# RWKV steps of a diffusion trunk: the last step's tail and the next step's front issued half a level earlier between the levels of the inverse, and the key transposes issued behind the transfer products

## The chip, the cores and the metric

The program runs on one core of one Trainium2 chip. The time is device time of one execution in microseconds (us); lower is better. TensorE (PE in the rows) does the matmuls and transposes into PSUM, VectorE (DVE) and ScalarE (ACT) the elementwise work and the evictions, GpSimd (POOL) a share of the masking and products, SyncE (SP) issues the DMAs of the layer shown here. Each engine works through its own instructions in the order in which they were issued and meets the others only at semaphores.

## What is computed

A trunk of four layers (attention, RWKV, windowed attention, attention, each followed by an MLP) over 128 context and 256 latent tokens of width 1024. The change lies in the RWKV layer alone. Its core, for each of 16 heads of width 64 and in both directions of time, is

```python
def step(s, inp):
    rt, wt, kt, vt, at, bt = inp
    sa = jnp.einsum('bhvk,bhk->bhv', s, at)
    s = s * wt[:, :, None, :] + sa[..., None] * bt[:, :, None, :] + vt[..., None] * kt[:, :, None, :]
    return s, jnp.einsum('bhvk,bhk->bhv', s, rt)
```

scanned over the tokens. Around it stand, before the scan, the decay `w` and the rate `a` (each a low-rank product, a bias and a sigmoid), a normalised key `kk`, and `b = kk * a`; after it, a group norm over each head, a bonus `sum(r * k * r_k) * v`, and a gate from another low-rank product. All of these are per channel or per head.

## The kernel before

The layer works on 128 channels, two heads, at a time: KT = 8 **steps** j = 0 to 7. The 384 tokens are cut into 6 chunks of 64. Inside a chunk the recurrence becomes products of 64x64 blocks and the inverse of a triangular block, both directions (z = 0, 1) side by side. Each engine runs, in turn for every j, a **main** generator of step j and woven into it a **side** generator that holds the **tail** of step t = j-1 (group norm, bonus, gate) and the **front** of step n = j+1 (sigmoids, scan of the decays, normalised key, the blocks that the inverse starts from).

Main of a step: five levels of the inverse. A level is, per direction, 12 block products (L1922, "X" here), a copy of the result by ScalarE (L2120), 24 block products, 12 at the last level (L1937, L1941), and additions by VectorE (L2268, whose end the next level's X waits for, and L2269). Then the inverse is applied (L1952, copied by L2126), the transfer products follow (L1962, with additions L2275, L2278), the local states (L1978, L1981), a walk along the chunks (L2001) and the output (L2012 to L2023), after which ScalarE takes the sum y (L2035), with which the next main begins.

Side, tail of t: mean and bonus sums by TensorE (L1798, L1800), `yc` and `yb` by VectorE (L2178, L2182), gate product (L1803), square by ScalarE (L2049), variance product (L1807), logarithm and exponential (L2052, L2053), four VectorE operations (L2185 to L2191). Side, front of n: two low-rank products for the decay (`pe_lora`, both L1779), their sigmoids on ScalarE (L2061), two more products for the rate and their sigmoids, turning the state (L1830) and the key's norm (L1834), scans (L2203), L2208 and L2212, exponentials (L2082 to L2086), the key's root (L2090, L2091), L2215, then per direction L2218, L2220, L2223, L2227. From these TensorE makes the starting products (L1860, needed by L2235 and L2243), the lower blocks (L1870), and turns the keys by transposes (L1877; copied by L2095, L2097; read by L1885). L2250 and L2253 finish the block from which L1893 and L1899 prepare the next inverse.

Where a side piece stands among the main pieces is set by hand: both generators yield a number, and `weave` issues the side pieces whose number is not above that of the next main piece. A level spans 4.2 on this scale:

```python
def level_at(lev, z, second):
    return LEVEL * (lev - 1) + (1.8 if second else 0.0) + 0.9 * z
APPLY_AT, TRANSFER_AT, LOCAL_AT, WALK_AT, OUT_AT = (22.0, 23.2), (25.0, 26.2), (28.5, 29.5), (32.0, 34.0, 36.0), 38.0
```

The numbers are no times; an engine waits only at its semaphores. SyncE's queue is in order too: in the main of step j it stores the final state of step t = j-1 and then loads for n = j+1 the state and the three low-rank weights, into the half of `lora_w` that step t used, so that these loads wait for t's gate product (L1803). The call in which n is loaded is

```python
for j in range(KT):
    store_step(sp, j)          # waits fin_ready of step j
    if j + 2 < KT:
        load_step(sp, j + 2)   # state, then: if j >= 2: sp.wait_ge(sem("gate"), j - 1); lora_w (l_in)
```

L1696 is the load of the state and L1702 that of the three weights (in_rwkv_w, in_rwkv_a, in_rwkv_g, in this order). `l_in` counts their landing; the front's first product waits for all three.

The front of step 0 is woven in the same way between the last projections of the layer (L1747), and the tail of step 7 stands alone behind its main.

Of the kernel before, what the change touches and what calls it, by code (L numbers as in the profile page):

```python
# [112 lines left out]
def build(nc, I, O):  # L113

    ctx = ExitStack()
    with ctx:
# [1459 lines left out]
        def rwkv(layer, following, room):  # L1576
# [204 lines left out]
            def pe_side(pe, t, n):  # L1781
                if t:
                    G = t.G
                    yield 0.0
                    t.wait("s_new0", 5)
                    t.wait("s_new1", 5)
                    for z in range(2):
                        for hh in range(2):
                            r = head_half(hh)
                            mm = nc.tensor.matmul(psum[r, G + 2, 384 + CH * z:384 + CH * z + CH], SA[r, z, 4], K["ident64"][r],  # L1790
                                                  start=True, stop=True)
                    t.inc("fin_turned", mm)
                    for i in range(TT):
                        mm = nc.tensor.transpose(bank(G + 3, TT, P)[:, i], v_all[:, i, t.j * P:(t.j + 1) * P], K["ident"])
                    t.inc("v_turned", mm)
                    yield 1.0
                    t.wait("y_sum", 1)
                    t.inc("mean", nc.tensor.matmul(bank(G, TOK), K["blocks"], yT, start=True, stop=True))  # L1798
                    t.wait("bonus_in", 1)
                    t.inc("bonus_sum", nc.tensor.matmul(bank(G + 1, TOK), K["blocks"], t.b["bonus"], start=True, stop=True))  # L1800
                    yield 2.5
                    t.wait("v_taken", 1)
                    t.inc("gate", nc.tensor.matmul(bank(G + 3, TOK), lora_w[:, t.j % 2, 2], mids[:, 2], start=True, stop=True))  # L1803
                    yield 5.0
                    t.wait("fin_ready", 1)
                    t.wait("yc_sq", 1)
                    t.inc("var", nc.tensor.matmul(bank(G + 2, TOK), K["blocks"], sq2, start=True, stop=True))  # L1807
                if n:
                    G, b = n.G, n.b
                    yield 6.5  # L1810
                    n.wait("l_in", 48)
# [5 lines left out]
                    pe_lora(n, 1, G + 1)  # L1817
                    yield 10.0
                    if t:
# [3 lines left out]
                    pe_lora(n, 3, G)  # L1823
                    yield 11.0
                    n.wait("raw", 3)
# [11 lines left out]
                    for z in range(2):  # L1837
# [34 lines left out]
                        n.inc("low", mm)  # L1872
                        yield 26.0 + 8 * z
                        n.wait("mc_ready", z + 1)
# [153 lines left out]
            def act_side(act, t, n):  # L2028
                if t:
# [13 lines left out]
                    if t.j:  # L2043
                        act.wait_ge(sem("state_out"), t.j * 32)
                    t.inc("fin_ready", nc.scalar.activation(stage_out.rearrange("p z c -> p (z c)"),
                                                            psum[:, G + 2, 384:384 + 2 * CH], ACT.Copy))
                    yield 4.0
                    t.wait("yc", 1)
                    t.inc("yc_sq", nc.scalar.activation(sq2, tmp, ACT.Square))  # L2049
                    yield 6.0  # L2050
                    t.wait("var", 1)
                    t.link("gn_log", nc.scalar.activation(sq2, bank(G + 2, TOK), ACT.Ln, scale=1.0 / HD, bias=K["gn_eps"]))  # L2052
                    t.inc("gn_std", nc.scalar.activation(sq2, sq2, ACT.Exp, scale=-0.5))  # L2053
                if n:
# [8 lines left out]

                    yield 8.0
                    gate_of(0)
                    gate_of(1)
                    yield 9.5
                    if t:
                        t.wait("yb", 1)
                    n.inc("kk_sq", nc.scalar.activation(sq, k_all[:, n.j], ACT.Square, scale=step_vec(V_KK, n.j)))  # L2070
                    yield 11.0
                    gate_of(2)
# [6 lines left out]
                    for z in range(2):  # L2079
                        yield 12.5 + 2.5 * z  # L2080
                        n.wait("scan", z + 1)
                        n.inc("powers", nc.scalar.activation(pp[:, z, :, 1 - z:CH + 1 - z], own(cum[:, z]), ACT.Exp,  # L2082
                                                             scale=-DECAY))
                        n.inc("powers", nc.scalar.activation(pi[:, z], cum[:, z], ACT.Exp, scale=DECAY))
                        end = CH - 1 if z == 0 else 0
                        n.inc("ends", nc.scalar.activation(b["ends"][:, z], own(cum[:, z])[:, :, end], ACT.Exp, scale=-DECAY))  # L2086
                        if z == 0:
                            yield 14.0
# [41 lines left out]
            def pool_side(pool, t, n):  # L2130
                if n:
                    b = n.b
                    yield 13.5
                    for z in range(2):
# [5 lines left out]
                    for z in range(2):  # L2140
                        yield 16.0 + z
# [3 lines left out]
                    yield 18.5  # L2145
                    n.wait("kd_sum", 1)
# [21 lines left out]
            def dve_side(dve, t, n):  # L2168
                if t:
# [4 lines left out]

                    yield 2.5
                    t.wait("mean", 1)
# [5 lines left out]
                    t.inc("yb", nc.vector.tensor_tensor(yT, bank(G + 1, TOK), vT, ALU.mult))  # L2182
                    yield 7.5
# [3 lines left out]
                    yield 8.5  # L2187
                    t.wait("yb", 1)
# [3 lines left out]
                if n:  # L2192
# [6 lines left out]
                    for z in range(2):  # L2199
                        yield 10.0 + z  # L2200
# [4 lines left out]
                    yield 12.0  # L2205
# [4 lines left out]
                    yield 13.0  # L2210
                    n.wait("kk_sum", 1)
                    n.inc("kk_max", nc.vector.tensor_scalar(inv, bank(G + 1, TOK), 1e-24, None, ALU.max))  # L2212
                    yield 15.5
                    n.wait("kk_std", 1)
                    link(nc.vector.scalar_tensor_tensor(kn, k_all[:, j], step_vec(V_KK, j), inv, ALU.mult, ALU.mult))  # L2215
                    for z in range(2):
                        yield 16.5 + 2 * z
# [3 lines left out]
                        yield 17.5 + 2 * z  # L2221
                        before = pp[:, z, :, 0:CH] if z == 0 else pp[:, z, :, 1:CH + 1]
# [283 lines left out]
```

## Time and profile before

| | us |
|---|---|
| median of 3 runs | 2709.53 (2705.73 to 2713.18) |
| the profiled execution | 2707.18 |
| its span in the trace | 2705.4 |
| TensorE busy | 2478.0 (92%) |
| VectorE busy | 1113.1 (41%) |
| ScalarE busy | 880.6 (33%) |
| GpSimd busy | 313.6 (12%) |

The shares are averages over four layers; the RWKV steps take the stretch from 848 to 1249 us of the span and have other shares than the rest. They are read from the timeline of each engine (instructions in order of time, with the idle time ahead of each and what ended it). The matmul ends in a trace are modelled, and a 32-bit matmul shows as two records.

### The profile page before, as it was taken

Reading aid. Unit: us, or ns where it says so; the run is one execution under the profiler, and the core shown is the slowest. Engines: PE = TensorE matmul, PEld = TensorE weight load, DVE = VectorE, ACT = ScalarE, POOL = GpSimd, SP = SyncE. Lnnn points to the kernel's source line nnn. Section 1 sums busy time; section 2 is a strip of 40 time slices with the busy share of each in tenths; the row PEclk is TensorE's granted clock in tenths of the full one; section 3 lists DMA queues with packets and bytes.
Section 4 is the critical chain, followed back from the end, with each engine's and each line's share of the span. In section 5 each row is a group of like instructions: output and inputs, shape, how many; then the busy total and the mean of one; then the engine's idle time right before and its main releaser. Section 6 shows DMA issues by size and latency. Waiting matters only on the chain. (4 is left out here: it accounts for less than half of the span.)

```text
span 2705.4 us, 51674 instructions
## 1 busy us (share of the span) xinstructions
PE 2478.0 (92%) x21864; PEld 1988.5 (74%) x21864; DVE 1113.1 (41%) x2087; ACT 880.6 (33%) x1611; POOL 313.6 (12%) x307
## 2 busy tenths in 40 slices
PE   4998889999898888888899999989999999789999
PEld 2566569998576777776699985448999767459999
DVE  2124344332504657653434334534333321734443
ACT  1224433332212444341333223523333232623332
POOL 0000020100003334330210100002111000011111
PEclk7999989999899999999899999998999999989999
DMA  8651156565221000001565641126666323024441
GB/s 275 202 171 63 33 177 195 189 197 157 59 94 53 8 13 8 8 10 34 172 201 186 194 152 47 51 64 201 202 193 195 109 79 108 1 78 126 128 131 60
DMA packets 310246, 312.75 MB, mean 116 GB/s; under 512 B 14306, under 2 KB 308012, under 8 KB 309932
## 3 DMA queue, kind: packets, MB, share of 16 engines
q1 hardware_dynamic: 302784, 304.09, 35.4%
q10 hardware_dynamic: 7276, 5.95, 0.7%
q8 instruction: 145, 2.38, 0.4%
q14 instruction: 41, 0.34, 0.0%
HBM read 305.55 MB, written 4.46 MB: 115 GB/s over the span
## 5 line engine op out<-in xcount | busy, mean ns | idle before, releaser
L633 PE MATMUL psum<-parts 128*128 128x384 f32 x6144 | 1118.0, 340 | 42.2 <-POOL parts L715 42.2
L633 PEld LDWEIGHTS psum<-parts 128*128 128x128 f32 x6144 | 1074.7, 190 | 89.3 <-issue 45.0
L729 DVE TENSOR_TENSOR parts<-slab,parts 128x2048 fp32r<-128x2048 f32 x128 | 293.4, 2292 | 208.5 <-ACT parts L675 208.5
L675 ACT ACTIVATE parts<-slab 128x2048 fp32r<-128x2048 f32 x128 | 244.8, 1912 | 374.7 <-PE psum L633 368.4
L438 DVE SCALAR_TENSOR_TENSOR xT<-psum,mod,xT 128x128 f32<-128x128 f32 x320 | 118.0, 412 | 431.8 <-PE psum L633 280.8
L721 POOL TENSOR_TENSOR parts<-room_mlp,parts 128x384 fp32r<-128x384 f32 x128 | 130.0, 1015 | 878.9 <-DVE room_mlp L739 878.9
L850 PE MATMUL psum<-hT,slab 128*128 128x384 f32 x512 | 177.5, 502 | 8.8 <-DVE hT L420 8.8
L739 DVE TENSOR_TENSOR room_mlp<-hT 128x384 f32<-128x384 f32 x128 | 71.4, 558 | 246.6 <-ACT hT L680 246.6
L680 ACT ACTIVATE hT<-psum 128x384 f32<-128x384 f32 x128 | 63.0, 492 | 327.7 <-PE psum L633 327.7
L850 PEld LDWEIGHTS psum<-hT,slab 128*128 128x128 f32 x512 | 98.5, 195 | 78.8 <-issue 18.3
L715 POOL TENSOR_TENSOR parts<-hT,parts 128x384 fp32r<-128x384 f32 x32 | 31.8, 1000 | 1032.7 <-ACT parts L706 1032.7
L376 ACT ACTIVATE hT<-xT 128x384 f32<-128x384 f32 x56 | 29.3, 523 | 188.6 <-DVE xT L438 182.8
L898 DVE SCALAR_TENSOR_TENSOR room<-room,small 128x384 f32<-128x384 f32 x32 | 19.8, 618 | 165.7 <-ACT room L888 165.6
L916 PE MATMUL psum<-slab,hT 128*128 128x256 f32 x384 | 84.1, 382 | 0.0
L782 PE MATMUL psum<-room,slab 128*128 128x384 f32 x256 | 83.9, 486 | 0.0
L1922 PE MATMUL psum<-room 64*64 64x64 f32 x1920 | 72.1, 223 | 12.7 <-DVE room L2268 9.6
L916 PEld LDWEIGHTS psum<-slab,hT 128*128 128x128 f32 x384 | 73.8, 192 | 10.3
L2164 POOL TENSOR_TENSOR room<-room,const 128x384 f32<-128x384 f32 x64 | 66.0, 1047 | 126.5 <-PE psum L1922 126.5
L1922 PEld LDWEIGHTS psum<-room 64*64 64x64 f32 x1920 | 63.1, 137 | 22.8 <-DVE room L2268 16.0
L2268 DVE TENSOR_TENSOR room<-psum,room 128x384 f32<-128x384 f32 x64 | 35.2, 550 | 107.5 <-PE psum L1941 107.0
L1100 DVE TENSOR_REDUCE room<-psum 128x1 f32<-128x384 f32 (+1 forms) x96 | 40.3, 461 | 93.0 <-PE psum L1067 92.8
L268 PE MATMUL psum<-ada_slab,cond_pad 128*32 128x256 f32 x1152 | 77.1, 385 | 0.0
(268 smaller groups left out, 3114.4 us busy)
## 6 DMA issues: line engine op xcount, KB each, us to landing
slab<-in_mlp_w SPq DMA_DIRECT2D x128, 1024.0 KB, 5.4
ada_slab<-in_ada_w SPq DMA_DIRECT2D x96, 1024.0 KB, 7.7
slab<-in_da_wqkv SPq DMA_DIRECT2D x24, 1024.0 KB, 5.2
slab<-in_rwkv_wrkv SPq DMA_DIRECT2D x12, 1024.0 KB, 5.4
slab<-in_da_wo SPq DMA_DIRECT2D x8, 1024.0 KB, 5.3
slab<-in_swa_wqkv SPq DMA_DIRECT2D x6, 1024.0 KB, 5.1
slab<-in_rwkv_wo SPq DMA_DIRECT2D x4, 1024.0 KB, 5.4
slab<-in_swa_wo SPq DMA_DIRECT2D x4, 1024.0 KB, 5.3
```

Source lines behind the costliest of these rows:

```text
L268: mm = nc.tensor.matmul(psum[strip:strip + STRIP, 6, 0:SLAB], cond_pad[:, k, CONDAT - 2 * s:CONDAT - 2 * s + STRIP], ada_slab[:, s % ADA_S ...
L438: ins = nc.vector.scalar_tensor_tensor(x, acc[:, t], gate, x, ALU.mult, ALU.add)
L633: mm = nc.tensor.matmul(out, x(a), y(b), start=first and n == 0, stop=last and n == 2)
L675: nc.scalar.activation(w[:, r % 2, 0], slab[:, g % SLOTS], ACT.Copy).then_inc(sem("hi_ready"), 1)
L721: nc.gpsimd.tensor_tensor(hid[:, 1, n], square[:, n % 4], hid[:, 0, n].bitcast(F32), ALU.subtract)\
L729: nc.vector.tensor_tensor(w[:, r % 2, 1], slab[:, (start + r) % SLOTS], w[:, r % 2, 0].bitcast(F32), ALU.subtract).then_inc(split_ready, 1)
L739: nc.vector.tensor_tensor(square[:, n % 4], hT[:, n], hT[:, n], ALU.mult)\
L782: return nc.tensor.matmul(bank(WIDE[g % 4], TOK), slab[:, (start + u) % SLOTS, k, j * P:(j + 1) * P], src[:, k], start=k == 0, stop=k == K ...
L850: mm = nc.tensor.matmul(bank(n % 2, TOK), slab[:, (start + n // 2) % SLOTS, k, at:at + P], hT[:, k], start=k == 0, stop=k == KT - 1)
L916: mm = nc.tensor.matmul(bank(g % 2, SLAB), hT[:, k, t * P:(t + 1) * P], slab[:, (start + u) % SLOTS, k], start=k == 0, stop=k == KT - 1)
L1922: mm = nc.tensor.matmul(psum[head_half(1 - q_), G + 2 * z, i * CH:(i + 1) * CH], mask_at(st.j, lev)[q, z, i], T[q, z, i], start=True, stop ...
L2164: st.inc("lm_ready", nc.gpsimd.tensor_tensor(mask_at(st.j, lev)[:, z], LA[:, z], over(levels[:, z, lev - 1], 6), ALU.mult))
```

## The change

No operation is added, removed or altered. Twenty-four pieces of the four side generators get other numbers: nearly the whole tail from `yc` on and nearly the whole front up to L2223 go down by 1.5 to 2.4, about half of a level's 4.2. The transposes of the keys of direction 0 go from 26 up to 27, past the second transfer product at 26.2; those of direction 1 stay at 34. SyncE's order and the main generators stay as they are. Three of the changed numbers:

```diff
-                    yield 5.0
+                    yield 3.0
                     t.wait("fin_ready", 1)
                     t.wait("yc_sq", 1)
                     t.inc("var", nc.tensor.matmul(bank(G + 2, TOK), K["blocks"], sq2, start=True, stop=True))
                 if n:
                     G, b = n.G, n.b
-                    yield 6.5
+                    yield 4.2
                     n.wait("l_in", 48)
...
-                        yield 26.0 + 8 * z
+                        yield (27.0, 34.0)[z]
                         n.wait("mc_ready", z + 1)
```

TensorE in the main of a step with tail and front, behind the second product of level 1, before. The rows left out are level 2's product of direction 0; L1807 is the variance, L1779 the front's first two low-rank products.

```order
L1922 MATMUL psum<-room 64x64 [waits lm_ready,t_new]
L1922 MATMUL psum<-room 64x64 x11
L1807 MATMUL psum<-room,const 128x384 [waits yc_sq,fin_ready]
L1922 MATMUL psum<-room 64x64 [waits lm_ready,t_new]
L1922 MATMUL psum<-room 64x64 x11
...
L1779 MATMUL psum<-room 128x384 [waits yc,l_in]
L1779 MATMUL psum<-room 128x384 [waits yb]
```

The same place now:

```order
L1807 MATMUL psum<-room,const 128x384 [waits yc_sq,fin_ready]
L1779 MATMUL psum<-room 128x384 [waits yc,l_in]
L1779 MATMUL psum<-room 128x384 [waits yb]
L1922 MATMUL psum<-room 64x64 [waits lm_ready,t_new]
L1922 MATMUL psum<-room 64x64 x11
L1922 MATMUL psum<-room 64x64 [waits lm_ready,t_new]
L1922 MATMUL psum<-room 64x64 x11
```

Both low-rank products have moved from behind level 2's first product to ahead of level 2's X, with the variance; all of level 2 now stands behind their wait for `l_in`. In the same way the next two low-rank products, which wait for the first sigmoid (`raw`), have moved from behind level 3's X to ahead of it, and L1830 and L1834, which wait for the third sigmoid, to between level 3's two X.

VectorE from the normalised key (L2215) on, before; the pairs L2268 and L2269 ahead of it are level 4 of directions 0 and 1.

```order
L2268 TENSOR_TENSOR room_1<-psum,room_1 128x384 [waits inv_ready,inv_done]
L2269 TENSOR_TENSOR room_1<-psum,room_1 128x384
L2268 TENSOR_TENSOR room_1<-psum,room_1 128x384 [waits inv_ready,inv_done]
L2269 TENSOR_TENSOR room_1<-psum,room_1 128x384
L2215 SCALAR_TENSOR_TENSOR room_1<-hT,vecs,room_1 128x384 [waits kk_std]
L2218 TENSOR_TENSOR room_1<-room_1 128x384 [waits fstep]
L2220 TENSOR_TENSOR room_1<-room_1 128x384 [waits powers,fstep]
L2223 SCALAR_TENSOR_TENSOR room_1<-room_1 128x6x64
L2227 TENSOR_TENSOR room_1<-room_1 128x384 [waits kd_sum,kd_ready]
```

The same place now:

```order
L2215 SCALAR_TENSOR_TENSOR room_1<-hT,vecs,room_1 128x384 [waits kk_std]
L2218 TENSOR_TENSOR room_1<-room_1 128x384 [waits fstep]
L2220 TENSOR_TENSOR room_1<-room_1 128x384 [waits powers,fstep]
L2268 TENSOR_TENSOR room_1<-psum,room_1 128x384 [waits inv_ready,inv_done]
L2269 TENSOR_TENSOR room_1<-psum,room_1 128x384
L2223 SCALAR_TENSOR_TENSOR room_1<-room_1 128x6x64
L2227 TENSOR_TENSOR room_1<-room_1 128x384 [waits kd_sum,kd_ready]
L2268 TENSOR_TENSOR room_1<-psum,room_1 128x384 [waits inv_ready,inv_done]
L2269 TENSOR_TENSOR room_1<-psum,room_1 128x384
```

Three front operations now stand ahead of level 4's additions of direction 0, and five ahead of those of direction 1.

TensorE at the transfer products (L1962, two directions) and the key transposes of direction 0 (L1877), before:

```order
L1870 MATMUL psum<-room 64x64 [waits lb_ready]
L1870 MATMUL psum<-room 64x64 x11
L1962 MATMUL psum<-room,ada_slab 64x128 [waits taw_in]
L1962 MATMUL psum<-room,ada_slab 64x128 x11
L1877 MATMUL psum<-const,room 128x128 [waits mc_ready]
L1877 MATMUL psum<-const,room 128x128 x5
L1962 MATMUL psum<-room,ada_slab 64x128 [waits taw_in]
L1962 MATMUL psum<-room,ada_slab 64x128 x11
```

The same place now:

```order
L1870 MATMUL psum<-room 64x64 [waits lb_ready]
L1870 MATMUL psum<-room 64x64 x11
L1962 MATMUL psum<-room,ada_slab 64x128 [waits taw_in]
L1962 MATMUL psum<-room,ada_slab 64x128 x11
L1962 MATMUL psum<-room,ada_slab 64x128 [waits taw_in]
L1962 MATMUL psum<-room,ada_slab 64x128 x11
L1877 MATMUL psum<-const,room 128x128 [waits mc_ready]
L1877 MATMUL psum<-const,room 128x128 x5
```

The transposes have moved from between the two transfer products to behind both.

## Rows read from the trace of the kernel before

**Rows 1.** Timeline of ScalarE, the step's first row: start, duration, operation [idle before <-releaser].

```profile
899.16 0.49 ACT L2035 ACTIVATE room<-psum 128x384 f32<-128x384 f32 x1 [2.40 <-PE psum L2023]
949.75 0.49 ACT L2035 ACTIVATE room<-psum 128x384 f32<-128x384 f32 x1 [2.40 <-PE psum L2023]
```

**Rows 2.** Timeline of VectorE in step 1.

```profile
903.84 0.56 DVE L2268 TENSOR_TENSOR room<-psum,room 128x384 f32<-128x384 f32 x1 [9.00 <-PE psum L1941]
...
908.63 0.56 DVE L2268 TENSOR_TENSOR room<-psum,room 128x384 f32<-128x384 f32 x1 [1.68 <-PE psum L1941]
...
921.42 0.94 DVE L2215 SCALAR_TENSOR_TENSOR room<-hT,vecs,room 128x384 f32<-128x384 f32 x1
...
924.67 1.34 DVE L2223 SCALAR_TENSOR_TENSOR room<-room 128x384 f32<-128x384 f32 x1
925.94 0.54 DVE L2227 TENSOR_TENSOR room<-room 128x384 f32<-128x384 f32 x1
```

**Rows 3.** Timeline of TensorE in step 1.

```profile
903.70 0.91 PE L1803 MATMUL psum<-room 128*128 128x384 f32 x2
...
905.29 0.86 PE L1922 MATMUL psum<-room 64*64 64x64 f32 x24
906.09 0.91 PE L1807 MATMUL psum<-room,const 128*128 128x384 f32 x2
...
908.48 0.92 PE L1779 MATMUL psum<-room 64*128 64x384 f32 x4
...
926.38 1.54 PE L1860 MATMUL psum<-room 64*64 64x128 f32 x48 [2.29 <-DVE room L2223]
928.37 2.60 PE L1952 MATMUL psum<-ada_slab,room 64*64 64x128 f32 x42 [0.46 <-DVE room L2269]
...
932.24 0.88 PE L1877 MATMUL psum<-const,room 128*128 128x128 f32 x6
933.04 0.89 PE L1962 MATMUL psum<-room,ada_slab 64*64 64x128 f32 x24
...
936.20 0.88 PE L1893 MATMUL psum<-const,room 128*64 128x128 f32 x12 [0.78 <-DVE room L2253]
```

**Rows 4.** Timeline of ScalarE in step 1.

```profile
909.43 1.28 ACT L2061 ACT_TABLE_LOAD   x1
910.72 1.05 ACT L2061 ACTIVATE room<-psum,vecs 128x384 f32<-128x384 f32 x2
```

**Rows 5.** Timeline of SyncE: issue of the last low-rank weight, steps 0, 1 and 2.

```profile
850.75 0.43 SPq L1702 DMA_DIRECT2D room<-in_rwkv_g  x1
906.30 0.43 SPq L1702 DMA_DIRECT2D room<-in_rwkv_g  x1
956.03 0.43 SPq L1702 DMA_DIRECT2D room<-in_rwkv_g  x1
```

**Rows 6.** That tile's loads, 840 to 1210 us: from issue to landing.

```profile
DMA to landing us min/median/max: 1.9/2.0/4.6
```

**Rows 7.** Timeline of TensorE: gate of step 2, gate and first low-rank products of step 6.

```profile
954.23 0.91 PE L1803 MATMUL psum<-room 128*128 128x384 f32 x2
1159.58 0.91 PE L1803 MATMUL psum<-room 128*128 128x384 f32 x2
1164.77 0.92 PE L1779 MATMUL psum<-room 64*128 64x384 f32 x4 [0.34 <-DMA room<-in_rwkv_g]
```

**Rows 8.** Timeline of TensorE: front of step 0, then step 0's level 2.

```profile
798.84 0.92 PE L1779 MATMUL psum<-room 64*128 64x384 f32 x4 [0.67 <-ACT room L2061]
...
813.30 1.54 PE L1860 MATMUL psum<-room 64*64 64x128 f32 x48 [1.27 <-DVE room L2223]
...
855.14 1.00 PE L1922 MATMUL psum<-room 64*64 64x64 f32 x13 [2.47 <-issue]
```

**Rows 9.** Stretches of steps 1 and 2: length, busy per engine, PEclk, DMA, GB/s.

```profile
924.00:928.00 4.00, 1.63 (x52) 1.33 (x48) 3.96 (x6) 0.00 (x0) 3.41 (x3) 1.00 0.00 0
977.75:979.75 2.00, 2.00 (x40) 2.00 (x34) 1.97 (x6) 0.00 (x0) 0.30 (x1) 0.50 0.04 12
```

More of the change, by code:

```diff
@@ L1817, in pe_side @@
                     pe_lora(n, 1, G + 1)
-                    yield 10.0
+                    yield 7.6
                     if t:
@@ L1823, in pe_side @@
                     pe_lora(n, 3, G)
-                    yield 11.0
+                    yield 8.6
                     n.wait("raw", 3)
@@ L2046, in act_side @@
                                                             psum[:, G + 2, 384:384 + 2 * CH], ACT.Copy))
-                    yield 4.0
+                    yield 1.9
                     t.wait("yc", 1)
                     t.inc("yc_sq", nc.scalar.activation(sq2, tmp, ACT.Square))
-                    yield 6.0
+                    yield 4.0
                     t.wait("var", 1)
@@ L2062, in gate_of @@
                                                           bias=step_vec(v + i % 2, n.j)))
-                    yield 8.0
+                    yield 5.7
                     gate_of(0)
                     gate_of(1)
-                    yield 9.5
+                    yield 7.2
                     if t:
@@ L2070, in act_side @@
                     n.inc("kk_sq", nc.scalar.activation(sq, k_all[:, n.j], ACT.Square, scale=step_vec(V_KK, n.j)))
-                    yield 11.0
+                    yield 8.7
                     gate_of(2)
@@ L2079, in act_side @@
                     for z in range(2):
-                        yield 12.5 + 2.5 * z
+                        yield 10.2 + 2.5 * z
                         n.wait("scan", z + 1)
@@ L2087, in act_side @@
                         if z == 0:
-                            yield 14.0
+                            yield 11.7
                             n.wait("kk_max", 1)
@@ L2132, in pool_side @@
                     b = n.b
-                    yield 13.5
+                    yield 11.2
                     for z in range(2):
@@ L2140, in pool_side @@
                     for z in range(2):
-                        yield 16.0 + z
+                        yield 13.7 + z
                         n.wait("powers", 2 * z + 1)
@@ L2144, in pool_side @@
                                                                  pp[:, z, :, 1 - z:CH + 1 - z], ALU.mult))
-                    yield 18.5
+                    yield 16.2
                     n.wait("kd_sum", 1)
@@ L2173, in link @@
                         t.link("tstep", ins)
-                    yield 2.5
+                    yield 1.0
                     t.wait("mean", 1)
@@ L2182, in dve_side @@
                     t.inc("yb", nc.vector.tensor_tensor(yT, bank(G + 1, TOK), vT, ALU.mult))
-                    yield 7.5
+                    yield 5.2
                     t.wait("gn_std", 1)
@@ L2186, in dve_side @@
                     link(nc.vector.tensor_scalar(tmp, tmp, step_vec(V_LNW, j), step_vec(V_LNB, j), ALU.mult, ALU.add))
-                    yield 8.5
+                    yield 6.2
                     t.wait("yb", 1)
@@ L2199, in dve_side @@
                     for z in range(2):
-                        yield 10.0 + z
+                        yield 7.7 + z
                         n.wait("raw", z + 1)
@@ L2204, in dve_side @@
                                                                    ALU.mult, ALU.add))
-                    yield 12.0
+                    yield 9.7
                     for z in range(2):
@@ L2209, in dve_side @@
                                                             ALU.mult, ALU.add))
-                    yield 13.0
+                    yield 10.7
                     n.wait("kk_sum", 1)
                     n.inc("kk_max", nc.vector.tensor_scalar(inv, bank(G + 1, TOK), 1e-24, None, ALU.max))
-                    yield 15.5
+                    yield 13.2
                     n.wait("kk_std", 1)
@@ L2216, in dve_side @@
                     for z in range(2):
-                        yield 16.5 + 2 * z
+                        yield 14.2 + 2 * z
                         link(nc.vector.tensor_tensor(rate[:, z], rate[:, z], kn, ALU.mult))
@@ L2220, in dve_side @@
                         n.inc("bt_ready", nc.vector.tensor_tensor(rate[:, z], rate[:, z], pi[:, z], ALU.mult))
-                        yield 17.5 + 2 * z
+                        yield 15.2 + 2 * z
                         before = pp[:, z, :, 0:CH] if z == 0 else pp[:, z, :, 1:CH + 1]
```

## The prediction

> **What bounds the kernel now.** I read first the timeline of ScalarE for the rows that open each step: step 1 runs from 899.16 to 949.75, that is 50.59 us [rows 1]. The seven steps that also carry a front are the only place where the change acts, with the front of step 0 ahead of them; outside the RWKV layer nothing moves. The timeline of VectorE comes next. In step 1 it stands idle for 9.00 us ahead of level 1's first addition and 1.68 ahead of level 2's [rows 2]; from level 2's second addition (910.32) to the end of the masks (931.5) it works without a gap. TensorE waits for it: 2.29 us ahead of L1860, ended by L2223, then 0.46 ahead of L1952, and 0.78 ahead of L1893 [rows 3]. So in the middle of a step VectorE ends last, and behind it the chain L1860, L1952, L1962, L2275, L2253, L1893. Before 910 it is the other way round: VectorE waits for TensorE's level products.
>
> SyncE is the third queue to read, because the front's first products (L1779) wait for weights. The last of the three is issued at 906.30 in step 1 and 956.03 in step 2 [rows 5]; the loads of that tile take 1.9 to 4.6 us from issue to landing, 2.0 in the median [rows 6]. They are issued behind the gate product L1803, whose weights they overwrite.
>
> **The change part by part.** *Low-rank products ahead of level 2.* Counted from the start of the gate product, L1779 stands at 908.48 - 903.70 = 4.78 before [rows 3]. The last weight lands at 906.30 + 2.0 - 903.70 = 4.60 in step 1, at 956.03 + 1.9 - 954.23 = 3.70 in step 2, and at about 5.14 in step 6, where TensorE's start at 5.19 is what the landing released after a wait of 0.34 [rows 3, 5, 6, 7]. Read in the same way from gate, issue and landing, the six steps 1 to 6 give 4.60, 3.70, 4.67, 4.89, 5.10 and 5.12, 4.68 in the mean. So today these loads land just as they are needed. Now the products stand behind the variance alone: the gate's start, 1.59 to where level 2's X stood (905.29), then the variance in X's place for 0.91 less the overlap of records, say 0.85, together 2.44 [rows 3]. That the variance can run so early is not in doubt: its input `yc` now falls into the 9.00 us in which VectorE is idle [rows 2]. The weights do not come earlier, for the gate has not moved and SyncE's order has not either. TensorE therefore stands at L1779 for 4.68 - 2.44 = 2.24 us a step, between 1.26 (step 2) and 2.70 (step 6). Queued behind it are level 2's X for both directions, and for them wait ScalarE's copies, its table load and the sigmoids behind these, and all further levels. Six steps: 13.4 us; bounds 7.6 and 16.2. The cover that would make the wait free would be slack between level 2 and L1860; the next paragraph shows that the new order has none.
>
> *The order of the levels and the front, without that wait.* Until the end of level 2's products TensorE does the same instructions as before, so it gets there at the same time. Then it waits for the first sigmoid: ScalarE copies both X of level 2, loads a table for 1.28 and takes some 0.58 for the first of the two sigmoids [rows 4]; that leaves TensorE about 1.0 us idle, and the wait for the third sigmoid between level 3's X another 1.1. These two come for free: VectorE, which before did the tail ahead of level 3, has now done it, and finishes level 3 and L2212 at about 919.3, against 919.5. From there on the order costs. L2215 starts at about 919.6 (the key's root on ScalarE is ready then) instead of 921.42. L2215, L2218 and L2220 take 924.67 - 921.42 = 3.25; then come level 4's two additions of direction 0 (some 0.94), L2223 with 925.94 - 924.67 = 1.27, L2227 with some 0.47, and only then level 4's addition of direction 1, 0.53 [rows 2]. That is 926.05. Level 5's X of direction 1, its copy and its product need some 0.96 + 0.49 + 0.85 more, and L1860, which stands behind them on TensorE, starts at 928.35 instead of 926.38 [rows 3]. Its 48 records issue in some 1.34, so L1952 starts at 929.69 instead of 928.37: 1.32 later. Before, all of level 5 was over by then and only its additions were outstanding.
>
> *Key transposes.* They leave the place between the two transfer products; the slot is 933.04 - 932.24 = 0.80 [rows 3]. The second transfer product, its additions, L2250, L2253 and thus L1893 come earlier by it. The transposes themselves come 0.8 later; their copies by ScalarE then end about when TensorE is free for L1885, which costs nothing of that as I count it, but would cost up to 0.8 if the copies came later. Net of this and the paragraph before: 1.32 - 0.80, taken as 0.5 a step, 3.0 us in six; bounds -0.8 (the transposes help and the order costs nothing) and 1.3 (the reverse), -4.8 to 7.8.
>
> *Step 0's main.* Its front has no tail beside it, but the weights for step 1 are issued late there, at 850.75, and take the longest of all, 4.6: they land at 855.35 [rows 5, 6]. The products would be up at about 851.1 now. TensorE however stood still anyhow in that place, 2.47 us until 855.14, for nothing that the profile shows [rows 8]. So only the part of the front behind it is later: the two products, 0.9 to 1.7 by clock, and the two waits for sigmoids. I take 2.5, bounds 0 and 5.
>
> *Front of step 0 among the projections.* The first two low-rank products now stand one projection earlier, so their sigmoids are done when the next two are up: the wait of 0.67 goes, and the front is ready before L1860, so its 1.27 goes too [rows 8]. The stretch is bound by TensorE otherwise. -1.9 us; bounds -2.6 (a further wait of 0.66 goes) and 0.
>
> *Step 7* has a tail and no front, hence no wait for weights; its level 3 comes at the same time. 0.
>
> Sum: 13.4 + 3.0 + 2.5 - 1.9 = 17.0. Against the profiled execution of 2707.2 (span 2705.4) that is 2724.2. The median of the runs shown is 2.35 above that execution, so the forecast for the median is **2726.5**. All bounds at once give 0 to 29 us.
>
> **Rivals.** *The load is hidden (no difference).* If the weights were there when TensorE reaches L1779, the first term falls away and step 0's shrinks to about 0.5: 3.0 + 0.5 - 1.9, 2711. For it: two halves of `lora_w` exist, and the loads are small. Against it: the half is only free after the gate, and in step 6 TensorE waited 0.34 even 2.7 us further on [rows 7]. The Trainium skill (Trainium Kernel Development and Optimization, Best Practices) counsels double buffers so that loads run beside compute; by that rule this rival would hold, but the trace's 0.34 shows that these two halves do not hide the load even now.
>
> *VectorE stays the bound (faster).* If VectorE's row of work still decided when L1860 and L1952 start, the change would give back its wait of 1.68 [rows 2] in six steps and the 1.9 ahead of step 0: -12, 2697.5. It decides this way from the point where level 4's additions of direction 1 come early enough that level 5 is over before L2223 ends. Both the weights and the sigmoids would have to come some 2 us earlier than I read them. I see no row for that.
>
> *The clock (slower still).* In step 1 TensorE idled 2.29 us ahead of L1860 and the granted clock stayed at 1.00 through the stretch around it; in step 2 an idle time like it was followed by a stretch at 0.50, half of 2.4 GHz [rows 3, 9]. Step 2 took 52.0, 1.4 more than step 1. The steps of the kernel before lose 3.9 in this way over steps 2 to 6. The new order has an idle time at L1779 of the same size, and several shorter ones behind it, all on the chain that counts. If each of six steps loses 1.4 once, 8.4 - 3.9 = 4.5 come on top, 2731; if twice, 13, 2739.5. I put this case at 2734. The Trainium skill (TensorE: Matmul & The Clock Gate, HAM oscillation — how this bites in real kernels) says that waits between short bursts of matmuls drop the engine to half its clock again and again; step 2 agrees, step 1 does not.
>
> **How the numbers follow.** The forecast with its own spread (2718 to 2732) gets 0.65, the clock 0.17, the hidden load 0.12, VectorE as the bound 0.06. The range takes in the clock case and the lower bound of the wait: 2715 to 2738. About 0.3%, 8 us, is what a measurement of this kernel tells from no change. Slower by more: 0.82; within: 0.12; faster: 0.06.
>
> **What would show it.** Right: in the timeline of TensorE after, an idle time of 1.3 to 2.7 us ahead of the first L1779 of steps 1 to 6, ended by the DMA of in_rwkv_g; further ones of about 1 us ended by ScalarE's L2061; L1860 released by level 5's chain and no longer by L2223; steps of 53 to 54 us; L1877 behind both L1962, with L1893 closer behind L1952 than the 7.83 of before (936.20 - 928.37). Wrong: no wait ended by in_rwkv_g, or steps of 51 us in spite of it, which would mean slack that I did not find between level 2 and L1860.

## The result and the profile after

The changed kernel takes 2723.21 us in the median of five runs (2720.95 to 2724.66), beside 2712.43 for the kernel before, run beside it (2705.73 to 2715.82): ratio 1.0044, 95% interval 1.0032 to 1.0057. It is slower by 10.8 us, a little over the 0.3% that a measurement of this kernel can tell. The profiled executions differ by 13.8 us of span, 2719.2 against 2705.4; that of the kernel before, at 2707.2, lies 5.2 below the median of the runs beside it.

The timeline of ScalarE gives the step's first rows after (start, duration, operation, idle before), which answer to [rows 1]:

```profile
898.49 0.49 ACT L2035 ACTIVATE room<-psum 128x384 f32<-128x384 f32 x1 [2.40 <-PE psum L2023]
952.11 0.49 ACT L2035 ACTIVATE room<-psum 128x384 f32<-128x384 f32 x1 [2.40 <-PE psum L2023]
```

Step 1 takes 53.62 instead of 50.59. The timelines of TensorE and then of SyncE in step 1, which answer to [rows 3, 5], show why:

```profile
903.23 0.91 PE L1803 MATMUL psum<-room 128*128 128x384 f32 x2
904.94 0.91 PE L1807 MATMUL psum<-room,const 128*128 128x384 f32 x2
907.58 0.92 PE L1779 MATMUL psum<-room 64*128 64x384 f32 x4 [1.73 <-DMA room<-in_rwkv_g]
908.42 1.61 PE L1922 MATMUL psum<-room 64*64 64x64 f32 x48
912.62 0.92 PE L1779 MATMUL psum<-room 64*128 64x384 f32 x4 [1.05 <-ACT room L2061]
```

```profile
904.18 0.33 SPq L1702 DMA_DIRECT2D room<-in_rwkv_w  x1
904.55 1.00 SPq L1702 DMA_DIRECT2D room<-in_rwkv_a  x1
905.59 0.43 SPq L1702 DMA_DIRECT2D room<-in_rwkv_g  x1
```

The gate (L1803) and the loads behind it stand about where they stood; the products (L1779) have come up to them, are ready 2.62 after the gate's start, and wait 1.73 for the last load. The waits of TensorE over steps 1 to 6 (engine and line waited for, us in total, times, longest), two rows of the kernel before and then the four largest after:

```profile
PE psum L1860 <- DVE room L2223: 15.9, 6, 2.8
PE psum L1779 <- DMA room<-in_rwkv_g: 0.7, 2, 0.3
```

```profile
PE psum L1922 <- DVE room L2268: 16.3, 18, 1.4
PE psum L1779 <- DMA room<-in_rwkv_g: 10.4, 6, 2.4
PE psum L1830 <- ACT room L2061: 6.4, 6, 1.1
PE psum L1779 <- ACT room L2061: 5.2, 6, 1.1
```

L1860 is in no row of this view any more: level 5 releases it now, not L2223 as in [rows 3]. In place of its wait stand the two rows of the sigmoids (L2061) and a longer wait of the levels' X for L2268, which was 7.8 before. The six steps in windows of their own (length, busy time of each engine, PEclk, DMA share, GB/s), before and then after:

```profile
899.16:949.75 50.59, 43.50 (x1337) 36.52 (x1332) 33.02 (x62) 21.94 (x45) 18.76 (x17) 1.00 0.04 10
949.75:1001.75 52.00, 45.08 (x1337) 38.22 (x1331) 33.02 (x62) 21.81 (x45) 18.78 (x17) 0.97 0.04 10
1001.75:1052.91 51.16, 44.54 (x1337) 37.75 (x1332) 33.04 (x62) 21.82 (x45) 18.77 (x17) 0.97 0.04 10
1052.91:1104.14 51.23, 44.78 (x1337) 37.89 (x1331) 33.05 (x62) 21.80 (x44) 18.78 (x17) 0.97 0.04 10
1104.14:1155.09 50.95, 43.41 (x1337) 36.33 (x1331) 33.03 (x62) 21.93 (x44) 18.77 (x17) 1.00 0.04 10
1155.09:1206.58 51.49, 44.39 (x1337) 37.67 (x1331) 33.03 (x62) 21.92 (x45) 18.78 (x17) 0.97 0.04 10
sum 307.42, PE 265.70 PEld 224.38 DVE 198.19 ACT 131.21 POOL 112.65; mean PE 44.28 PEld 37.40 DVE 33.03 ACT 21.87 POOL 18.77
```

```profile
898.49:952.11 53.62, 44.64 (x1337) 37.53 (x1332) 31.99 (x62) 21.93 (x45) 18.55 (x17) 0.97 0.04 10
952.11:1004.05 51.94, 43.36 (x1336) 36.18 (x1331) 31.71 (x62) 21.92 (x45) 18.55 (x17) 1.00 0.04 10
1004.05:1057.81 53.76, 44.60 (x1337) 37.62 (x1332) 31.99 (x62) 21.93 (x45) 18.56 (x17) 0.97 0.04 10
1057.81:1109.85 52.04, 43.62 (x1336) 36.44 (x1331) 31.71 (x62) 21.92 (x44) 18.55 (x17) 1.00 0.04 10
1109.85:1165.83 55.98, 47.34 (x1336) 40.26 (x1331) 32.00 (x62) 21.94 (x45) 19.05 (x17) 0.91 0.04 9
1165.83:1220.33 54.50, 46.08 (x1337) 38.90 (x1331) 32.04 (x62) 21.93 (x44) 18.56 (x17) 0.94 0.04 9
sum 321.84, PE 269.62 PEld 226.93 DVE 191.46 ACT 131.56 POOL 111.82; mean PE 44.94 PEld 37.82 DVE 31.91 ACT 21.93 POOL 18.64
```

Take from each step its own wait for the load (1.73, 1.26, 2.01, 1.35, 2.43 and 1.60): 51.89, 50.68, 51.75, 50.69, 53.55 and 52.90 are left. In the kernel before, the steps at a mean clock of 1.00 took 50.59 and 50.95, those at 0.97 took 51.16 to 52.00. So at the same clock a step without its wait is as long as before, and what is left over stands in the last two steps, at 0.91 and 0.94. That splits the loss into a wait and a clock; the experiments test both.

### The profile page after: what moved, and what is told of

Its sections match the earlier page's. It is cut to its first block and busy times, and to the rows that moved or that the text cites. A ratio compares the mean times of both kernels' runs of the same rounds, so it can differ in the third digit from the quotient of the medians.

```text
span 2719.2 us, 51660 instructions
## 1 busy us (share of the span) xinstructions
PE 2478.7 (91%) x21864; PEld 1987.9 (73%) x21864; DVE 1107.5 (41%) x2087; ACT 881.0 (32%) x1611; POOL 312.3 (11%) x307
## 5 line engine op out<-in xcount | busy, mean ns | idle before, releaser
L1922 PE MATMUL psum<-room 64*64 64x64 f32 x1920 | 75.5, 232 | 21.1 <-DVE room L2268 21.1
L1922 PEld LDWEIGHTS psum<-room 64*64 64x64 f32 x1920 | 66.4, 144 | 38.2 <-DVE room L2268 24.9
L1941 PE MATMUL psum<-room,ada_slab 64*64 64x64 f32 x1920 | 77.2, 234 | 0.2
```

Of the source, the lines that this page charges most:

```text
L1922: mm = nc.tensor.matmul(psum[head_half(1 - q_), G + 2 * z, i * CH:(i + 1) * CH], mask_at(st.j, lev)[q, z, i], T[q, z, i], start=True, stop ...
L1941: mm = nc.tensor.matmul(psum[r, G + 2 * z + 1, i * CH:(i + 1) * CH], X[r, z, i], TTr[r, z, i], start=True, stop=True)
```

## Experiments

Theory A: the wait for the low-rank weights is the loss. Theory B: the new order of levels and front costs, and the wait lies in slack. In the table, "wait" is TensorE's wait for those loads over steps 1 to 6, "idle" and "busy" are TensorE's over the same steps.

| kernel | median us | ratio to before, 95% | wait | idle | busy | six steps |
|---|---|---|---|---|---|---|
| before | 2710.5 to 2712.4 | 1 | 0.7 | 41.72 | 265.70 | 307.42 |
| after | 2723.21 | 1.0044 (1.0032 to 1.0057) | 10.4 | 52.22 | 269.62 | 321.84 |
| after_again | 2720.87 | 1.0038 (1.0024 to 1.0052) | 9.9 | 53.11 | 266.09 | 319.20 |
| e1_products_back | 2707.80 | 0.9991 (0.9982 to 1.0000) | 0 | 38.35 | 266.21 | 304.56 |
| e2_weights_early | 2708.24 | 0.9995 (0.9986 to 1.0004) | 0 | 43.44 | 264.03 | 307.47 |
| e9_first_load_alone | 2712.61 | 1.0010 (1.0001 to 1.0019) | 5.8 | 48.17 | 264.98 | 313.15 |
| e11_six_loads | 2743.89 | 1.0123 (1.0107 to 1.0140) | 23.6 | 65.05 | 276.31 | 341.36 |
| e3_products_alone | 2721.84 | 1.0040 (1.0027 to 1.0054) | 8.5 | 50.01 | 267.81 | 317.82 |
| e4_keys_back | 2725.53 | 1.0053 (1.0039 to 1.0067) | 10.1 | 56.84 | 267.38 | 324.22 |
| e5_keys_only | 2707.70 | 0.9993 (0.9984 to 1.0002) | 0.3 | 36.24 | 270.54 | 306.78 |
| e8_before_weights_early | 2710.84 | 1.0001 (0.9992 to 1.0010) | 0 | 40.22 | 267.21 | 307.43 |
| e7a_products_later | 2693.58 | 0.9944 (0.9930 to 0.9958) | 0 | 33.62 | 263.21 | 296.83 |
| e7_products_later_keys_behind | 2682.05 | 0.9896 (0.9881 to 0.9911) | 0 | 22.74 | 261.47 | 284.21 |

**The products back.** The changed kernel with the first two products where they were:

```diff
-                    yield 4.2
+                    yield 6.5
                     n.wait("l_in", 48)
```

> The changed kernel with one number put back: the first two low-rank products (L1779) again at 6.5, behind level 2's first product; everything else as changed. Theory A (the wait for the weights is most of the loss): no wait on in_rwkv_g above 0.35 us in steps 1 to 6, those steps 51.0 to 51.8 us, the kernel 0 to 4 us slower than the one before, so some 8 to 11 us faster than the changed one. Theory B (the order of levels and front itself costs, and the wait lies in slack): the wait is gone but the steps stay at 53 us and the kernel within 3 us of the changed one.

The wait is gone and so is the whole loss; I had kept 0 to 4 us of it. One label of more than twenty carries it.

**The loads early.** The products stay at 4.2; the loads of in_rwkv_w and in_rwkv_a, whose halves nobody reads any more, go ahead of the gate, a step earlier, with semaphores of their own:

```diff
+            def load_wa(sp, j):
+                if j >= 2:
+                    sp.wait_ge(sem("lora"), 4 * (j - 1))
...
-                    n.wait("l_in", 48)
+                    pe.wait_ge(sem(f"l_in{n.j % 2}"), 32 * (n.j // 2 + 1))
```

> The changed kernel with all its numbers, but the two weights that the front's products read are loaded a step earlier (into their third of lora_w, once the products of the step before last have read it), each half with its own semaphore; only the gate's weight still waits for the gate. Theory A: the wait at the first L1779 is gone, in step 0 too (4.16 us in the changed kernel), steps 1 to 6 take 51.0 to 51.8 us, the kernel is between 2 us faster and 3 us slower than the one before. Theory B: steps of 53 us, kernel as the changed one.

The order of the change is kept in full here. The gate (L1810 in this kernel), the products (L1785), the first L1952 (L1959) in step 1, and the windows' sum:

```profile
902.50 0.91 PE L1810 MATMUL psum<-room 128*128 128x384 f32 x2
905.04 0.92 PE L1785 MATMUL psum<-room 64*128 64x384 f32 x4
927.84 1.37 PE L1959 MATMUL psum<-ada_slab,room 64*64 64x128 f32 x22
sum 307.47, PE 264.03 PEld 221.55 DVE 195.36 ACT 131.50 POOL 111.97; mean PE 44.01 PEld 36.92 DVE 32.56 ACT 21.92 POOL 18.66
```

The products start without a wait, and six steps take 307.47 against 307.42 before (1.7 more idle, 1.7 less busy). Theory B falls: the order by itself costs nothing that can be measured. The same loads on the kernel before are the control:

> The kernel before, with in_rwkv_w and in_rwkv_a loaded a step early as in e2_weights_early. The kernel before waited for these loads 0.7 us in all, so theory A expects no change: 2708 to 2713. If loading early helped in some other way (fewer transfers in a row beside the gate, say), this one would be faster than the kernel before by 3 us or more, and e2_weights_early would have recovered its time for a reason that isn't the wait.

2710.84, no change; loading early helps only where something waits for it.

**A smaller and a larger wait.** First each product waits for its own load alone; then the three loads are split into six, with all six waited for:

```diff
-.then_inc(sem("l_in"), 16)
+.then_inc(sem(f"l_in{i}"), 16)
...
-                    n.wait("l_in", 48)
+                    n.wait("l_in0", 16)
```

> The changed kernel, but its low-rank products wait for one load each instead of for all three: the first two for in_rwkv_w, the third and fourth for in_rwkv_a, the gate's product for in_rwkv_g; the loads are issued where they were. In the changed kernel's step 1 the gate starts at 903.23, in_rwkv_w is issued at 904.18, 0.95 after it, and the first product was ready 2.62 after it. With 1.9 from issue to landing, in_rwkv_w is there 2.85 after the gate's start. Theory A (the wait for the transfer is the loss, microsecond by microsecond): the wait of 1.73 a step falls to about 0.2, the six steps lose 9 of their 14.4 us, and the time is about 2713 to 2715. Theory B (the new order costs, the wait lies in slack): the wait falls just as much and the time stays at 2721 to 2725.

```diff
+                    for h in range(2):
+                        r = slice(64 * h, 64 * h + 64)
-                    sp.dma_start(lora_w[:, j % 2, i], w[:, j * P:(j + 1) * P]).then_inc(sem("l_in"), 16)
+                        sp.dma_start(lora_w[r, j % 2, i], w[r, j * P:(j + 1) * P]).then_inc(sem("l_in"), 16)
```

> The changed kernel, with each of the three loads split into two of 64 partitions, so that SyncE issues six in a row and the first products wait for all six: at about 0.43 for an issue the last one starts some 1.3 later. Theory A: the wait grows from 1.73 to about 3.0 a step, 18 in six steps, and the time by about 8 us, to 2729 to 2733. Theory B: no more than 2725. The clock: if longer waits bring more stretches at half clock, TensorE's busy time over six steps lies above the 269.6 of the changed kernel, and the time beyond 2733.

The timelines of TensorE and SyncE of e9_first_load_alone in step 1:

```profile
904.83 0.92 PE L1779 MATMUL psum<-room 64*128 64x384 f32 x4 [1.14 <-DMA room<-in_rwkv_w]
...
902.01 0.33 SPq L1702 DMA_DIRECT2D room<-in_rwkv_w  x1
```

I had the wait at 0.2 a step; it was 0.97 in the mean, because the first load of the row takes 2.82 here from issue to the product that it releases, not the 1.9 that I had borrowed from the last one. The time, 2712.61, came out at theory A's 2713 to 2715 all the same, and that is luck in part: with the wait that was left, 5.8 instead of 10.4, theory A by the microsecond gives some 4.6 off the changed kernel's 2723.21, and the profile has 4.1 less idle time but also 4.6 less busy time than the first profile of the changed kernel (1.1 less than the second). With six loads the wait was 3.9 a step where I had 3.0, and the time lies 10.9 beyond the 2733 at which I had theory A end. Set against the wait, the rows of the table line up: from e2 through e9, after_again, after and e11 the wait is 0, 5.8, 9.9, 10.4 and 23.6, the idle time is 43.4, 48.2, 53.1, 52.2 and 65.1. Of each microsecond of wait 0.9 is new idle time (21.6 by 23.6). The busy time rises too: 264.0, 265.0, 266.1, 269.6, 276.3. The instructions are the same, so this is the clock. Only the 276.3 of e11 lies clear of what the kernels without a wait show in the table (261.47 to 270.54); the mean clock over its whole executions is 0.958 to 0.962, that of the kernel before 0.960 to 0.966. In e11 the timeline of TensorE shows it at the wait itself (L1781 is L1779 there):

```profile
1025.09 1.65 PE L1781 MATMUL psum<-room 64*128 64x384 f32 x4 [4.29 <-DMA room<-in_rwkv_g]
```

The same two products (four records) that took 0.92 behind a wait of 1.73 take 1.65 here, at half clock (0.50 in the window behind the wait).

**Is there slack in the old order?** The kernel before with nothing but the products' label changed, which puts them behind the variance:

```diff
-                    yield 6.5
+                    yield 4.2
                     n.wait("l_in", 48)
```

> The kernel before with one label changed: its first two low-rank products come at 4.2, which puts them right behind the product of the variance, ahead of level 2's first product of direction 1 (half a level earlier than they were); everything else stands as in the kernel before. They are ready about 3.2 after the gate's start and the loads are there about 4.35 after it (2.62 plus 1.73 in the changed kernel), so TensorE waits about 1.1 in a step, 6.7 in six. Theory A (such a wait is always paid): 2716 to 2718. Theory B (in the order before, VectorE sets the end of the front, TensorE waits 2.65 a step for it behind these products, and a wait ahead of that is taken out of the later one): the time stays at 2708 to 2712 and the wait of the fifth line's products for L2223 falls by about as much as the new wait is long.

TensorE's waits over its six steps:

```profile
PE psum L1860 <- DVE room L2223: 16.3, 6, 2.9
PE psum L1779 <- DMA room<-in_rwkv_g: 8.5, 6, 1.9
```

The later wait for L2223 did not shrink; it was 15.9 before. So the old order, in which VectorE ends last in the middle of the step, has no slack for TensorE's early wait either, and the time is 2721.84, above the 2716 to 2718 that I gave to theory A: the wait was 1.4 a step and not 1.1, which is 1.8 in six, and TensorE's busy time is 2.1 above that of the kernel before. Why VectorE's later stretch moves along with it I only argue: its queue is opened by the level products, and these stand behind the wait.

**The key transposes.** Once put back in the changed kernel (the edit shown), once moved alone in the kernel before:

```diff
-                        yield (27.0, 34.0)[z]
+                        yield 26.0 + 8 * z
```

> The changed kernel with the key transposes of direction 0 put back between the two transfer products. Theory A counts their move as a gain of 0.8 us a step, so this kernel is 5.6 us slower than the changed one (seven steps). Rival: the move gains nothing, since L1885 waits for the copies of the transposes and L1893 stands behind it; then the kernel is within 1.5 us of the changed one.

> The kernel before with the move of the key transposes alone. If the move gains by itself: L1893 waits 0.5 us less for L2253 and comes 0.5 us earlier in each of seven steps, the kernel 3.5 us faster than before (0.13%). If the copies of the transposes are the limit: no change, within 1.5 us.

The idle time answers: 4.6 us more with the keys back (56.84 against 52.22; 3.7 against the second profile of the changed kernel), 5.5 us less with them moved alone (36.24 against 41.72), where the expectations come to 4.8 and 3.0 in six steps. The time hardly shows it. In the one profile of e5 all six steps run at a mean clock of 0.97 and TensorE is busy for 4.8 us more than in that of the kernel before, which takes nearly all of it back; the medians, 2.3 above the changed kernel and some 3 below the kernel before, have the expected sign, but their intervals do not set them apart.

**Does the clock's part belong to the wait?**

> The changed kernel once more, for a second profile: in the first, six steps took 321.84 us, with 52.22 of TensorE idle and 269.62 busy, two of the steps at a mean granted clock of 0.91 and 0.94. If the clock's part of the loss belongs to the wait, the second profile has steps under 0.97 again and a busy time of 267 us or more; if it was chance, all steps are at 0.97 or 1.00, the busy time is 264 to 266 and six steps take 317 to 319 us. Time 2720 to 2725 either way.

```profile
sum 319.20, PE 266.09 PEld 223.27 DVE 191.12 ACT 131.52 POOL 111.29; mean PE 44.35 PEld 37.21 DVE 31.85 ACT 21.92 POOL 18.55
```

Busy 266.09 and no step under 0.97: as far as one more profile tells, the steps at 0.91 and 0.94 in the first were mostly chance. The runs agree: the mean clock of the whole execution is 0.962 to 0.967 in the ten of the changed kernel, 0.960 to 0.966 in those of the kernel before. A part does belong to the wait, and the traces show when. Six profiles have such a wait (after, after_again, e9, e11, e3, e4), 36 steps. Behind a wait of up to 1.73 the matmuls ran on at full clock in all 19 steps; behind 1.75 to 2.21 they fell to half clock in three of ten, behind 2.43 or more in all seven. The kernel before and the six variants without the wait show no half clock in this place. All others stand further back in the step, around level 5 and L1860, with the wait or without it; so do those of step 6 and the greater part of step 5 in the first profile. Two places of that profile show both outcomes: behind the 1.73 of step 1 the 48 records of L1922 (24 products) took 1.61 (first fence of TensorE above); behind 2.43 in step 5, 46 of them took 2.23:

```profile
1119.40 0.92 PE L1779 MATMUL psum<-room 64*128 64x384 f32 x4 [2.43 <-DMA room<-in_rwkv_g]
1120.24 2.23 PE L1922 MATMUL psum<-room 64*64 64x64 f32 x46
```

The Trainium skill (TensorE: Matmul & The Clock Gate, HAM oscillation — how this bites in real kernels) says that a wait for a transfer between short groups of matmuls brings the engine back at half clock each time; its example has waits about as long as those of e11. The six waits of e11 (3.61 to 4.33) agree; the shorter ones did it sometimes or not at all.

**A version that beats both.** What the loads no longer hide are the waits for ScalarE and VectorE. e7a is e2 with the third and fourth products behind level 3's first product of direction 0, the key sum behind that of direction 1, and ScalarE's table load behind the copy between; e7 also has VectorE's four operations on the keys of direction 0 behind level 4's additions, those of direction 1 behind level 5's:

```diff
-                    yield 7.6
+                    yield 8.6
...
-                    yield 8.6
+                    yield 9.6
...
+                    yield 9.5
                     nc.scalar.preload_act_table_set(LOG_EXP)
...
-                        yield 14.2 + 2 * z
+                        yield (15.4, 19.6)[z]
...
-                        yield 15.2 + 2 * z
+                        yield (15.6, 19.8)[z]
```

> e2_weights_early, with the third and fourth low-rank products moved behind the first product of level 3 in direction 0, and the key sum with the state's turn behind the first product of level 3 in direction 1 (on ScalarE the table load behind the copy that these feed). In e2_weights_early TensorE waits 1.06 at the third product and 1.06 at the state's turn in every step, both for the sigmoids of ScalarE (6.7 and 7.4 us over seven steps). If TensorE's waits are what is left to win, both fall below 0.3 and the time falls by 8 to 12 us, to about 2697 to 2701. If VectorE's chain behind the sigmoids (scan, additions) sets the end of the step, the idle time comes back at the inverse's levels and the time stays at 2706 to 2710.

> e7a_products_later, and on VectorE the four operations on the keys of direction 0 behind level 4's additions, those of direction 1 behind level 5's. In e2_weights_early level 4's addition stands behind three of these operations of 1.1 to 1.2 us each and TensorE waits 1.37 and 0.95 for it in a step. If that wait is on the path: another 6 to 14 us less than e7a, 2685 to 2695. If the keys are then late for the transfer products, TensorE waits for them instead and the time is that of e7a or a little more.

VectorE in a step of e7 (timeline); level 4's additions are L2276 and L2277, the key operations L2226 to L2235:

```profile
961.81 0.56 DVE L2276 TENSOR_TENSOR room<-psum,room 128x384 f32<-128x384 f32 x1 [0.68 <-PE psum L1948]
962.28 0.55 DVE L2277 TENSOR_TENSOR room<-psum,room 128x384 f32<-128x384 f32 x1
963.06 0.56 DVE L2276 TENSOR_TENSOR room<-psum,room 128x384 f32<-128x384 f32 x1 [0.23 <-PE psum L1948]
963.53 0.55 DVE L2277 TENSOR_TENSOR room<-psum,room 128x384 f32<-128x384 f32 x1
964.00 0.84 DVE L2226 TENSOR_TENSOR room<-room 128x384 f32<-128x384 f32 x1
```

The level's additions now run as soon as TensorE delivers. TensorE's two largest waits over six steps (L1929 is L1922 and L1884 is L1877 here), and the windows' sum:

```profile
PE psum L1929 <- DVE room L2276: 6.2, 12, 0.6
PE psum L1884 <- DVE room L2251: 4.0, 6, 0.7
```

```profile
sum 284.21, PE 261.47 PEld 218.41 DVE 187.26 ACT 130.06 POOL 104.61; mean PE 43.58 PEld 36.40 DVE 31.21 ACT 21.68 POOL 17.43
```

Idle time falls from 43.44 in e2 to 22.74; all six steps run at a mean clock of 1.00. Both came out better than I had written. Whether the same moves would win as much in the order of the kernel before was not tried.

## Why the prediction was right, and where its sizes were off

The direction and the cause held. TensorE waits for in_rwkv_g at the first L1779 of every step, as the first term said, and the two experiments that remove that wait, one by moving the products back (e1), one with the order kept (e2), remove the loss. The forecast of 2726.5 was 3.3 above the median, and so near by luck in part: the runs of the kernel before, taken beside it, have a median of 2712.43, 2.9 above the 2709.53 from which the forecast started. Median to median the loss is 10.8, and 9.8 in the second set of runs, about the new idle time of the six steps (10.5 and 11.4). The steps themselves, forecast at 53 to 54, took 51.94 to 55.98, 53.64 in the mean. From profile to profile, the row that ends step 7 moved from 1241.98 to 1256.07, by 14.1, where the sum had 17.0:

| term | forecast | measured |
|---|---|---|
| wait at the first L1779, six steps | 13.4 | 10.4; 9.9 in the second profile |
| order and keys, six steps | 3.0 | 0.05 without the wait (e2: 1.7 more idle, 1.7 less busy) |
| clock, in six steps (a rival) | not in the sum | 3.9 of busy time; 0.4 in the second profile |
| step 0's main | 2.5 | 0.9 |
| front of step 0 | -1.9 | -1.55 |
| step 7 | 0 | 0.3 |

*The wait* was mis-sized at both ends. The products were ready 2.62 after the gate's start where I had 2.44, and the loads were there 2.62 + 1.73 = 4.35 after it in the mean, where the trace of before gave 4.68. The prices were those of the right rows; the loads' time varies from step to step, and the six waits (1.26 to 2.43) lie inside the 1.26 to 2.70 that I gave.

*The order of the levels* I had put 1.32 a step above the old one, which was too much. The term that failed is L2223. I priced it with 1.27, from its start to that of the next operation in [rows 2]; VectorE's timeline after has 0.47 there (925.33 to 925.80):

```profile
925.33 0.54 DVE L2223 SCALAR_TENSOR_TENSOR room<-room 128x384 f32<-128x384 f32 x1
925.80 0.55 DVE L2227 TENSOR_TENSOR room<-room 128x384 f32<-128x384 f32 x1
926.27 0.55 DVE L2268 TENSOR_TENSOR room<-psum,room 128x384 f32<-128x384 f32 x1
```

Without that 0.80 my sum would have been 0.52. In e2, in a step at full clock, the first L1952 starts 25.34 after the gate (902.50 to 927.84); in the kernel before it was 24.67 in step 1 and 25.09 in step 4 (1108.63 to 1133.72), so the order costs 0.3 to 0.7. *The keys* bring L1893 7.20 behind L1952 (1089.05 to 1096.25 in step 4 after) instead of 7.83: 0.63, where I had 0.80. The two nearly cancel, which is why e2 takes as long as the kernel before.

*The clock*, a rival of 0.17, came in as a part: the net of 3.0 that I had put down to the order was nearly the 3.9 that the clock took in this one execution. The total looked nearer than its terms were; without e2 and the second profile I would have taken it for the order's price. Of the 3.9 that the prediction has the kernel before lose to the clock, 0.36 belongs to step 4, which ran at 1.00.

*Step 0.* The pause of [rows 8], 2.47 for nothing that the profile shows, was not kept beside the new wait but replaced by it: timeline of TensorE after,

```profile
853.82 0.92 PE L1779 MATMUL psum<-room 64*128 64x384 f32 x4 [4.16 <-DMA room<-in_rwkv_g]
854.66 2.72 PE L1922 MATMUL psum<-room 64*64 64x64 f32 x46
```

I had said so of the pause itself, but then charged the products behind it too. *The front of step 0* lost both waits that I named. The further one of 0.66, which only my lower bound had going, stayed; before, and then after:

```profile
800.42 0.45 PE L1830 MATMUL psum<-const,room 64*64 64x64 f32 x8 [0.66 <-ACT room L2061]
```

```profile
798.60 0.92 PE L1779 MATMUL psum<-room 64*128 64x384 f32 x4
800.22 0.45 PE L1830 MATMUL psum<-const,room 64*64 64x64 f32 x8 [0.71 <-ACT room L2061]
```

*The rivals.* The load was not hidden (10.4). VectorE did not stay the bound. The two waits for the sigmoids, about 1.0 and 1.1, came as forecast. "These two come for free" was true only against the kernel before: e7a took them away and six steps fell from 307.47 to 296.83.

## What to carry to other kernels

Before moving a consumer up, look at the queue that feeds it: a second half of a buffer hides a load only from the moment its last reader is done, so where the load is queued behind that reader, the consumer may come no nearer to it than issue plus landing. Such a load is best freed from readers that are not its own (here, two of the three tiles had none left). And split a difference into idle and busy time of the engine that decides: the clock can stand in for a term that was not there, and a second profile of the same kernel helps to tell which it was.

## What the hardware showed that I had not expected

Of three loads of 64 KB in a row on SyncE's queue, the first mostly takes longest to land: in the median of the changed kernel's steps 0 to 6 it is 2.6 for in_rwkv_w, 2.0 for in_rwkv_a and 2.0 for in_rwkv_g; in e9_first_load_alone 2.8, 2.1 and 2.0. In step 0 it was the last, with 4.6 against 4.0 for the first. An issue itself varies between 0.33 and 1.57.

An elementwise operation of VectorE on 128x384 tiles of SBUF alone takes 0.54, or up to 1.34, by its place. L2223 took 1.34 in [rows 2], beside GpSimd's L2147, a TENSOR_TENSOR from 924.30 to 925.60; after, beside GpSimd's L2148, a TENSOR_SCALAR from 925.43 on, it took 0.54. The price has to be taken for the place to which an operation moves.

Less idle time does not have to mean less time in one profile: e5 has 5.5 us less idle time than the kernel before and 4.8 more busy time, with one stretch at half clock in each step where the kernel before has one in four of six. That the one brings the other is not shown: the mean clock over the runs is 0.963 in the median of both.
